# Projections of scale*x with the row std and the shift term added by a rank-three product

### What is the reference?

```python
def _rmsnorm(x, gain):
    y = xf * lax.rsqrt(jnp.mean(xf * xf, axis=-1, keepdims=True) + EPS)
    return y * gain

mod = silu(c) @ w_ada + b_ada
shift, scale, gate = jnp.split(mod, 3, axis=-1)
h = _rmsnorm(x, norm_gain) * (1.0 + scale[:, None, :]) + shift[:, None, :]
qa, ka, va, ga, qb, kb, vb, gb = jnp.split(h @ w_in, IN_SPLITS, axis=-1)
...
# A: windowed attention with 8 query heads, 2 key/value heads, a sink per head
# B: 4 heads of differential attention over all keys; RMSNorm of the output
# q and k: RMSNorm per head of 64, then rotary positions
y = concat([ya * silu(ga), yb * silu(gb)]) @ w_out
return x + gate[:, None, :] * y          # S = 1024 tokens, D_MODEL = 1024, float32
```

### What was edited?

The projections no longer take h. They take (gain*(1+scale))*x, split into high and low, without 1/std and without shift. Since h = u/std + shift, the projection is (u W + std * (shift W)) / std. `shift W` is built on TensorE in the k loop from the raw W (`shift_rows`), with four column tiles of 32 output rows; so are the row sums of squares (`square_rows`), whose squares ScalarE writes over x after it was split. After the loop std and shift W are split into high and low and each key bank is closed with one product of three rows (`close_keys`). Keys then go through their RMSNorm per head with EPS * std^2 as bias; values are multiplied by 1/std where they are split, and their shift term is added at the output of attention B (`v_shift`). Attention A's keys and values get the same three rows. The own slot of h is rebuilt by GpSimd for the query projection. The low parts of W and the rotary tables move from GpSimd to VectorE; the low product of attention B moves from ScalarE to VectorE. W gets four landing slots for two, scale and shift of the adaLN matrix are loaded apart with three slots each, the first block of each is needed with only one block of x, and the second half of x comes after the loop. The values now stand ahead of the keys within each k.

```diff
...
+PROJ = (("V", 0, 4), ("V", 1, 5), ("V", 2, 6), ("K", 0, 0), ("K", 1, 1), ("K", 2, 2), ("K", 3, 3),
         ("V", 3, 7), ("A", 0, 0), ("K", 4, 4), ("K", 5, 5), ("K", 6, 6), ("K", 7, 2), ("V", 4, 7), ("V", 5, 4),
         ("Q", OWN, 3), ("V", 6, 5), ("V", 7, 6))
...
+            def scale_load(k):
+                if k == 3:
+                    sp.wait_ge(mod_first, 1)
+                elif k > 3:
+                    sp.wait_ge(scale_sum, k - 3)
+                sp.dma_start(scale_raw[:, k % 3, :], ada[1, k]).then_inc(scale_in[k % 3], 16)
+            def shift_load(k):
+                if k >= 3:
+                    sp.wait_ge(shift_sum, k - 2)
+                sp.dma_start(shift_raw[:, k % 3, :], ada[0, k]).then_inc(shift_in[k % 3], 16)
+            def w_load(k):
+                if k >= W_SLOTS:
+                    sp.wait_ge(w_row, k - W_SLOTS + 1)
+                sp.dma_start(w_raw[:, k % W_SLOTS, :], w_kv[k]).then_inc(w_in[k % W_SLOTS], 16)
             sp.dma_start(pos_i, positions).then_inc(load, 16)
             params_load(0, load)
...
+            sp.dma_start(cst[:, 0:LEAD], consts[:, 0:LEAD]).then_inc(load, 16)
+            scale_load(0)
+            x_load(0, 0)
+            w_load(0)
+            scale_load(1)
+            w_load(1)
+            x_load(0, 1)
+            shift_load(0)
+            for k in range(2, NK):
+                scale_load(k)
+                w_load(k)
                 if k == 2:
...
+                    params_load(1, gains_in)
                 elif k == 3:
...
+                    x_load(0, 2)
+                elif k == 5:
+                    x_load(0, 3)
+                shift_load(k - 1)
+            shift_load(NK - 1)
+            sp.dma_start(wkva_raw[:, :, :], w_kva).then_inc(kva_in, 16)
+            sp.wait_ge(scale_sum, NK - 1)
...
+            def three_products(o, slot, w, k, last, n=CW):
                 pe.matmul(o, h_of(slot, 0, k), w[:, k, 0, 0:n], start=(k == 0), stop=False)
                 pe.matmul(o, h_of(slot, 0, k), w[:, k, 1, 0:n], start=False, stop=False)
...
+            def shift_rows(k):
+                pe.wait_ge(shift_done, k + 1)
+                raw = w_raw[:, k % W_SLOTS, :].rearrange("p (a q d) -> p a q d", a=2, q=4)
+                for q in range(4):
+                    o = bank[7][quad(q), SW:SW + 2 * P].rearrange("p (a d) -> p a d", a=2)
+                    last = pe.matmul(o, shift_a[:, k:k + 1].broadcast_to([P, QUAD]), raw[:, :, q, :], start=False,
+                                     stop=False)
+                last.then_inc(w_row, 1)
+            def square_rows(half, k, b, column, first):
+                pe.wait_ge(x_squared, k + 1 if half == 0 else NK + k // 2 + 1)
+                for q in range(HT):
+                    last = pe.matmul(bank[b][quad(q), column:column + P], ones[:, 0:QUAD],
+                                     xt[:, half, k, q * P:(q + 1) * P], start=first, stop=(k == NK - 1))
+                if k == NK - 1:
+                    last.then_inc(x_ssq, 1)
+            def shift_rows_a():
+                pe.wait_ge(kva_in, 16)
+                for k in range(NK):
+                    for q in range(4):
+                        last = pe.matmul(bank[7][quad(q), SA:SA + HD], shift_a[:, k:k + 1].broadcast_to([P, QUAD]),
+                                         wkva_raw[:, k, q * HD:(q + 1) * HD], start=(k == 0),
+                                         stop=(k == NK - 1))
+                last.then_inc(wa_row, 1)
...
+            def close_keys(slots):
+                half = slots[0] // HT
+                pe.wait_ge(x_rows, half + 1)
+                pe.wait_ge(k_row_set, 1)
+                for s in slots:
+                    rows = head(s % HT, 3)
+                    pe.matmul(bank[BANK["K", s]], s_rows[half][rows, :], m_k[rows, :], start=False, stop=True
+                              ).then_inc(proj_done, 1)
+            take(6, scale_done, 1)
+            pe.wait_ge(setup_act, 1)
...
+            take(7, k_row_set, 1)
+            pe.wait_ge(zeros_set, 1)
+            pe.matmul(bank[7][:, 0:STD], ones[0:1, :], zeros[0:1, :], start=True, stop=False)
+            for k in range(NK):
+                pe.wait_ge(h_lo[0], k + 1)
                 for n, (kind, s, b) in enumerate(PROJ[:N_FIRST]):
...
+                    if k == 0:
+                        take_for(kind, s, b)
+                    if n in (0, 3):
+                        pe.wait_ge(w_lo, 2 * k + 1 if kind == "V" else 2 * k + 2)
+                    if n == 3 and k:
+                        shift_rows(k - 1)
+                        square_rows(0, k - 1, 7, SSQ, False)
+                    if n == 4 and k == NK - 1:
+                        shift_rows(k)
+                        square_rows(0, k, 7, SSQ, False)
+                    if n == 5 and k == NK - 1:
+                        pe.wait_ge(row_kept, 1)
+                        shift_rows_a()
+                        std_columns(0, 7, STD)
+                    if n == 6 and k == NK - 1:
+                        pe.wait_ge(row_kept, 2)
+                        pe.wait_ge(x_read, 1)
+                        spread_row(bank[7], 0, P).then_inc(k_row, 1)
+                    last = three_products(bank[b], s, wk if kind == "K" else wv, k, kind == "V" and k == NK - 1)
+                    if k == NK - 1 and kind == "V":
...
                     else:
...
+                        last = three_products(bank[b], s, wk if kind == "K" else wv, k, kind == "V" and k == NK - 1)
+                if kind != "K":
+                    last.then_inc(proj_done, 1)
             def keys_values_a():
                 take_for("A", 0, 0)
...
+                spread_row(bank[1][:, 4 * HD:8 * HD], 2 * P, HD).then_inc(a_row, 1)
+                pe.wait_ge(kva_lo_done, 2)
                 for s in range(WIN):
                     o = bank[s // 2][:, s % 2 * 4 * HD:(s % 2 + 1) * 4 * HD]
                     for k in range(NK):
                         pe.matmul(o, h_of(s, 0, k), wkva_hi[:, k, :], start=(k == 0), stop=False)
                         pe.matmul(o, h_of(s, 0, k), wkva_lo[:, k, :], start=False, stop=False)
...
+                        pe.matmul(o, h_of(s, 1, k), wkva_hi[:, k, :], start=False, stop=False)
+                    if s == 0:
+                        pe.wait_ge(a_row_set, 1)
+                    elif s == 1:
+                        pe.wait_ge(a_closed, 1)
+                    last = pe.matmul(o, s_first[head(s, 3), :], m_a[head(s, 3), :], start=False, stop=True)
+                    if s == 0:
+                        last.then_inc(a_closed, 1)
                 last.then_inc(proj_done, 1)
...
+            def own_row():
+                take(3, v_row_kept, 1)
+                pe.matmul(bank[3][:, OWN_STD:OWN_STD + P], row_of(OWN), std_first[:, :], start=True, stop=True
+                          ).then_inc(own_std, 1)
+            def second_squares():
+                pe.wait_ge(own_set, 1)
+                for k in range(NK):
+                    square_rows(1, k, 3, SSQ2, k == 0)
+            def second_close():
+                std_columns(1, 3, STD2)
+                close_keys((HT,))
+            def value_row():
+                pe.wait_ge(x_read, 2)
+                spread_row(bank[3], P, P).then_inc(v_row, 1)
...
+            project(9)
+            project(10, {0: turn_first, 3: second_squares, 4: turns(1), 6: second_close})
+            project(11, {0: close_then_turn, 4: turns(3)})
+            project(12, {0: close_turn_a, 4: turns(5)})
+            project(13, {0: close_last, 1: turns(6), 4: turns(7)})
...
+                act.wait_ge(h_lo[half], k + n)
+                act.activation(xt[:, half, k:k + n, :], xt[:, half, k:k + n, :], ACT.Square).then_inc(x_squared, 1)
+            def std_of(half, place):
+                act.wait_ge(x_ssq, half + 1)
+                act.activation(std_rows[half][:, :], place, ACT.Sqrt, bias=eps, scale=1.0 / D).then_inc(x_std, 1)
+                act.wait_ge(x_std, half + 1)
                 if half:
...
             def split_w(k):
...
+            def high_x(half, k):
+                act.wait_ge(x_in[4 * half + k // 2], 16)
+                act.wait_ge(scale_done, NK if half else k + 1)
+                act.activation((h_a, h_b)[half][:, :, 0, k, :], xt[:, half, k, :].rearrange("p (s t) -> p s t", t=P),
+                               ACT.Copy, scale=scale_a[:, k:k + 1]).then_inc(h_hi[half], 1)
...
+            high_x(0, 0)
+            split_w(0)
             act.wait_ge(silu_mm, 1)
             act.activation(silu_rows[:, :], ps[0][:, :, :].rearrange("p a c -> p (a c)"), ACT.Copy).then_inc(silu_set, 1)
...
+            for k in range(1, NK):
+                split_w(k)
+                high_x(0, k)
+                square(0, k - 1)
+                if k == 2:
                     act.wait_ge(angle_step, N_ANGLE_STEPS)
                     act.activation(cos_sin[:, 0, :, :].rearrange("p t d -> p (t d)"), ang_c, ACT.Sin).then_inc(setup_act, 1)
```

(135 more changed lines are left out.)

418 lines of the change are left out of this document (155 added, 263 removed).

### What did one profiled run look like?

How to read it: one execution, slowest core, us unless ns; L and a number is a source line. 1 busy time by engine, 2 the same in 40 slices (tenths; PEclk the granted TensorE clock), 3 DMA queues, 4 the chain that set the end, 5 groups by cost and what they waited for, 6 DMA issues and landing times.

```text
span 236.6 us, 2677 instructions; the slowest of 8 cores (231.9 to 236.6 us)
## 1 busy us (share of the span) xinstructions
PE 207.0 (87%) x943; PEld 152.6 (65%) x943; DVE 156.1 (66%) x238; ACT 92.3 (39%) x165; POOL 136.7 (58%) x124
## 2 busy tenths in 40 slices
PE   0678867888878999959999999998998979999994
PEld 0527745666656689848888857854565667578763
DVE  2255999999985799998855412313787866666414
ACT  2355222654427435322233211214465544966100
POOL 0844799584999971667965986570408986300000
PEclk9957599999999799988999999999999999999999
DMA  2999784899940000200006425849991226700002
GB/s 59 299 323 353 248 293 177 271 339 272 330 189 3 0 0 0 92 0 0 0 0 222 180 89 158 330 161 321 294 361 65 91 63 203 312 3 0 0 0 89
DMA packets 8222, 36.58 MB, mean 155 GB/s; under 512 B 1169, under 2 KB 1809, under 8 KB 6290
## 3 DMA queue, kind: packets, MB, share of 16 engines
q1 hardware_dynamic: 8210, 36.42, 45.3%
HBM read 35.89 MB, written 0.52 MB: 154 GB/s over the span
## 4 chain that ended last, share of the span: by engine, by line
PE 53%; DVE 29%; DMA 7%; ACT 6%; issue 2%; POOL 2%; SPq 1%; ACTq 0%; DVEq 0%
DVE xt L1041 7%; PE ps L409 6%; PE ps L407 6%; PE ps L408 6%; PE ps L649 6%; PE ps L575 6%; DMA ada_raw<-in_ada 4%; DMA xt<-in_x_t 3%; PE ps L487 3%; DVE ada_raw L1022 3%; DVE h_b L1052 3%; PE ps L413 2%; PE ps L602 2%; DVE ada_raw L1008 2%; DVE h_a L1052 2%
## 5 line engine op out<-in xcount | busy, mean ns | idle before, releaser
L1451 POOL TENSOR_TENSOR gate_in<-gate_in,small 128x512 f32<-128x512 f32 x16 | 18.7, 1167 | 17.5 <-DMA gate_in<-in_w_gate 17.5
L407 PE MATMUL ps<-wk,h_a 128*128 128x512 f32 x32 | 14.2, 443 | 10.2 <-DVE h_a L1052 8.7
L1350 POOL TENSOR_TENSOR wk<-w_raw,wk 128x512 fp32r<-128x512 f32 x8 | 13.4, 1679 | 16.0 <-ACT wk L734 15.8
L1041 DVE SCALAR_TENSOR_TENSOR xt<-xt,small,r_x 128x512 f32<-128x512 f32 (+1 forms) x17 | 20.7, 1229 | 1.7 <-ACT r_x L818 1.6
L1454 POOL TENSOR_TENSOR gate_row<-gate_row,gate_in 128x512 f32<-128x512 f32 x16 | 20.8, 1298 | 1.3
L1091 DVE TENSOR_REDUCE stat<-sq 128x8 f32<-128x512 f32 (+1 forms) x7 | 4.7, 665 | 17.9 <-ACT sq L798 11.0
L1350 POOL TENSOR_TENSOR wv<-w_raw,wv 128x512 fp32r<-128x512 f32 x8 | 16.2, 2028 | 0.0
L747 ACT ACTIVATE h_a<-xt,small 128x512 fp32r<-128x512 f32 (+1 forms) x9 | 6.1, 676 | 25.5 <-DVE small L1031 22.5
L407 PEld LDWEIGHTS ps<-wk,h_a 128*128 128x128 f32 x32 | 6.4, 200 | 14.3 <-DVE h_a L1052 11.6
L407 PE MATMUL ps<-wv,h_a 128*128 128x512 f32 x32 | 14.2, 443 | 0.0
L407 PE MATMUL ps<-wk,h_b 128*128 128x512 f32 x32 | 13.8, 430 | 0.0
(11 more groups left out here) (225 smaller groups left out, 600.1 us busy)
## 6 DMA issues: line engine op xcount, KB each, us to landing
ada_raw<-in_ada SPq DMA_DIRECT2D x6, 1024.0 KB, 9.1
xt<-in_x_t SPq DMA_DIRECT2D x8, 512.0 KB, 9.2
w_raw<-in_w_kv SPq DMA_DIRECT2D x8, 512.0 KB, 6.4
gate_in<-in_w_gate SPq DMA_DIRECT2D x16, 256.0 KB, 3.5
ada_third<-in_ada SPq DMA_DIRECT2D x2, 1024.0 KB, 12.4
w_qb<-in_w_own SPq DMA_DIRECT2D x1, 2048.0 KB, 9.3
w_qa<-in_w_own SPq DMA_DIRECT2D x1, 2048.0 KB, 8.5
w_ga<-in_w_own SPq DMA_DIRECT2D x1, 2048.0 KB, 10.0
```

The lines of the kernel that those rows point to most:

```text
L407: pe.matmul(o, h_of(slot, 0, k), w[:, k, 0, 0:n], start=(k == 0), stop=False)
L1041: dve.scalar_tensor_tensor(xt[:, half, k, tokens], xt[:, half, k, tokens], scale_a[:, k:k + 1], r_x[:, half, tokens], ALU.mult, ALU.mult). ...
L1350: pool.tensor_tensor(place[:, k, 1, :], w_raw[:, k % 2, half * CW:(half + 1) * CW], place[:, k, 0, :].bitcast(F32), ALU.subtract).then_inc ...
L1451: pool.tensor_tensor(gate_in[:, n % 2, :], gate_in[:, n % 2, :], silu_c[:, n // 2:n // 2 + 1].broadcast_to([P, CW]), ALU.mult).then_inc(ga ...
```

### What were the times without the change?

| what | value |
| --- | --- |
| time, median of 3 runs | 240.24 us (239.66 to 241.64) |
| profiled execution, span of the slowest core (core 4) | 236.6 us (all cores 231.9 to 236.6) |
| busy: PE / DVE / ACT / POOL | 207.0 / 156.1 / 92.3 / 136.7 us |
| mean granted TensorE clock, by core | 0.956 to 0.971 |
| DMA over the span | 36.58 MB, 155 GB/s |

### What happened to the run time?

The kernel now needs 1.1% more time.

The changed kernel took 243.88 us (median of 7 runs) against 241.35 us for the kernel before (median of 7 runs). The ratio is 1.0114, with a 95% interval of 1.0073 to 1.0155: it is 1.1% slower, where 232.7 us was forecast.

A forecast was written before the change was run, and what follows sets the result against it. Until about 80 us the feeding of the k loop, not its products, was taken to bind the kernel before. Terms of -10, +4, -0.5 and about -1 us made it 7.5 us faster: 232.7 us, range 225 to 239.

The forecast's parts named there:

- a GpSimd that competes less: Whole kernel: GpSimd competing less with VectorE was to take off about 1 us.
- Start and rate of the loop: K loop: first product at 13 us, 6.2 us per k with three limits close, loop ending at 63 us.
- The column tiles: Slower case: tiles do not overlap, adding 2.5 us per k, 7 us later; close stalls 12 us; 243 us. Slower: 0.09.
- The serial close: Behind the k loop: squares, std, shift row, rank-three factors and round trips add about 8 us, to near 71 against 81.
- the same DVE-PE chain remains: From the close near 71 us to the first transpose: chain as before, with only the spread row more.
- the second half was given 4 us: Until the queries, PE nearly full: the second half's squares, closing products and value row add about 4 us.
- Attention and output: After the queries: attention and output stay as they were, less about 0.5 us.

### Why was the prediction wrong?

**The main cause of the outcome** is the order of the vector work behind the k loop. The loop ended 14.5 us earlier (mean of eight cores, 66.1 us for 80.6), but the keys' norms, which free the PSUM banks for attention A's keys, were queued behind splits of the second half of x. With only that order changed, so that the first keys are squared, summed and normalised before those splits, the mean span of the cores with a clock above 0.93 fell from 238.2 to 231.3 us, under the 234.8 us of the kernel before. On these cores this one order therefore turns a gain of 3.5 us into a loss of 3.4 us. (The spans agree with the ratio of the total times, 1.0114: 238.2 to 234.8 is 1.014, inside its interval.) In total time the reordered kernel took 249.45 us against 239.71 us for the kernel before, so its gain is not shown in the metric itself.

By stages, in the two profiled executions: 13.2 us gained up to values 3 (the values of slot 3, the first projection behind the loop), then 7.7 us lost up to the first transpose, 8.9 us up to the query projection and 1.2 us up to the end. The forecast had 10 us gained, nothing lost in the first of these stretches, 4 us in the second, 0.5 us gained in the third and about 1 us more from a GpSimd that competes less.

**Start and rate of the loop: right in mechanism, small errors in size.** The prediction put the first product at 13 us and the loop at 6.2 us per block, to end at 63 us. The first product came at 16.4 us, because the first block of the scale matrix landed at 8.2 us and 32 short instructions of TensorE and a copy of silu followed. The loop then took 49.7 us. That is 6.2 us for each of eight blocks only on average: the middle blocks took 5.8 us, and the last one was long because much of the close that follows the loop ran inside it. VectorE's forms are shorter where GpSimd is silent: a sum over 1,024 columns takes 1.24 us for 1.80 us, a low part of h 0.76 us for 1.20 us.

**The column tiles: the danger named did not come.** The strongest way to a slower kernel was said to be that the tiles run one after the other. They do not: the eight instructions of a block's row sums of squares (four products of 32 output rows and 128 columns, two instructions each) take 0.26 us together. The same number of instructions, 128 columns with all 128 output rows each, takes 0.94 us in the spread of a row. The Trainium skill, page "TensorE: Matmul & The Clock Gate", section "Part 3: Packing small matmuls — row/col tiling", says that small products placed in different tiles of the array run at the same time; the trace agrees. So that the time came out near the 243 us named for this danger is chance: another mechanism cost it.

**The serial close: too dear in the sum.** It was put at 8 us behind the loop. From the start of the last block to the start of values 3 it is 10.9 us, 5.1 us more than a middle block, so the close cost about 5 us. Only 1.7 us of it (0.4 before) stand behind the last product of the loop; the rest is inside the 49.7 us.

**The step that failed: that behind the loop, up to the first transpose, "the same DVE-PE chain remains", at no cost.** In the kernel before, values 3 start at 81.0 us and the first transpose at 102.7, 21.7 us; in the changed kernel it is 67.8 to 97.2, 29.4 us, 7.7 us more. The chain was not the same. Before, one block's scaling of the second half stood ahead of the two norms that TensorE waits for, and all else behind them (VectorE, core 4; `xt` is that scaling, `kn` the two norms):

```profile
81.62 2.51 DVE L1041 SCALAR_TENSOR_TENSOR xt<-xt,small,r_x 128x512 f32<-128x512 f32 x1 [1.56 <-ACT r_x L818]
84.43 1.29 DVE L1105 TENSOR_TENSOR kn<-ps,stat 128x512 f32<-128x512 f32 x2
85.63 3.76 DVE L1041 SCALAR_TENSOR_TENSOR xt<-xt,small,r_x 128x512 f32<-128x512 f32 x3
```

In the changed kernel four blocks of its split stand in front, with the first values. TensorE ran dry for 4.3 us on core 7. Then its granted clock fell (values 3 to attention A's keys, core 7; the columns are window, length, busy time and count of PE, PEld, DVE, ACT and POOL, PEclk, DMA share, GB/s):

```profile
70.00:80.00 10.00, 5.75 (x27) 4.88 (x26) 7.42 (x12) 4.52 (x12) 5.07 (x5) 0.86 0.00 0
80.00:90.00 10.00, 10.00 (x64) 9.47 (x64) 6.24 (x10) 7.83 (x11) 0.54 (x1) 0.80 0.16 54
```

and the 72 products of attention A took 11.5 us for 8.6; with the first keys' norms put ahead of the splits the wait is gone and they take 9.6 us.

**A second step failed: the second half was given 4 us and cost 8.9 us.** First transpose to query projection takes 40.9 us for 32.0. By the distance between starts on the slowest cores, 5.6 us are new instructions with the gaps inside them (1.9 us row sums, 1.8 us the value row, 1.7 us four closing products, 0.2 us the small ones), for the 4 us forecast; with three of the value row's four products left out its 1.8 us stayed, so part of that is a wait. The rest was missing from the forecast, and it is time and not work: keys of slot 4 can be closed only when the std of their rows is known, which needs 32 products, a root, two splits and a product of columns, and this is done in the middle of the next projection. Key 4's norm then starts 10.0 us behind the first transpose for 4.7 us (VectorE, before on core 4, then after on core 7):

```profile
108.60 0.69 DVE L1105 TENSOR_TENSOR kn<-ps,stat 128x512 f32<-128x512 f32 x1
107.39 0.69 DVE L1268 TENSOR_TENSOR kn<-ps,stat 128x512 f32<-128x512 f32 x1
```

The later keys bunch up, and TensorE waits 1.9 us for a transpose and, on four of the eight cores, works at about half its rate for 3 us. With the first keys' norms ahead of the splits, the own slot's passes one by one, std of the second half early and those 32 products left out, the stretch takes 35.8 us and the mean span is 227.4 us, against 231.5 us with the first two of these changes alone; 1.9 us of that are the products, so the late std by itself costs at most about 2 us of the mean span, and how much of that is open. Spreading GpSimd's three passes over the own slot of h, which stood on the chain of waits, gave nothing in the changed kernel (238.2 us).

**Attention and output: forecast as 0.5 us less, in fact 1.2 us more.** From the query projection to the end it takes 100.0 us for 98.8, so the 1 us that a less busy GpSimd was to give does not show there either. On the slowest core it takes 102.1 us, on the others 99.2 to 100.2: on that core the first gate product waits 2.3 us for its weights (1.1 us before, core 4), and a few products behind that wait start 0.85 us apart for 0.43. That part was not tested by itself.

### What carries over to other kernels?

When a stage is made faster, lay out again what the next stage's first consumer waits for: a vector queue has one order, and what is placed early "because it is ready" delays what the tensor engine needs next. Moving a normalisation behind a product takes it off the loop but makes it a gate for whatever closes the product, so its sums should be scheduled a full round trip ahead of the first use. An operation that stands on the chain of waits is not yet the cause: take it away and see whether the next one stands there at the same time.

### What was not expected of the hardware?

A wait of one or two us costs more than itself when the granted clock falls behind it. In the changed kernel TensorE waited 1.9 us at 123.5 us; the window around it on core 7:

```profile
120.00:130.00 10.00, 8.11 (x32) 6.07 (x31) 5.24 (x10) 1.49 (x5) 6.56 (x8) 0.83 0.53 207
```

Its products then started 0.43 us apart for 0.23, the 1.2 GHz level for the 2.4 GHz level, over five products (about 1.2 us). The clock fell there on four of the eight cores; these took 41.2 us from the first transpose to the queries, the other four 40.5 to 40.6 us.

With the first keys' norms ahead of the splits and the own slot's passes one by one, all six cores above 0.93 waited 2.1 to 2.2 us a little later in the stretch. Core 0 kept a clock of 1.00 (40.1 us from the first transpose to the queries), the five others showed 0.96 and took 41.7 us. So the same wait cost 1.6 us more on most cores and nothing more on one. And with most of the second half's row sums left out besides, core 0 waited only 1.3 us (at 101.2 us) and its products then started 0.43 us apart all the same, as on four more of the eight cores. The length of the wait alone did not decide it in these traces.
